# Convolution, value and output-gate projections issued between the units of the attention, with x held in DRAM meanwhile

## What was changed

- The stage "conv" and its barrier are gone, and the vm/om product leaves the gates stage. Both are now 24 "side products" per layer (12 `vo`, 12 `cv`, 8 matmuls of 512 columns each). They are issued in halves of four matmuls between the units of the attention, and use PSUM banks 6 and 7 in turn. The ten modulation slabs of layer 0 and the transposes of the attention's output go the same way.
- Scores are issued two units ahead, not one.
- ScalarE does the evictions of the side products between exponentials. The sigmoid of om and the silu of the convolution become tanh, with the factor 1/2 and `1 + tanh` taken up by the weights and by a VectorE operation; the normaliser of hm takes up the rest (`4 * EPS`). VectorE reads the taps straight from PSUM. GpSimd's product of `sigom` with the norm weights is folded in.
- The results need 43 KB per partition during the attention. They stand where x stood: x is written to DRAM (6.3 MB per core) from the beginning of layer 0 and while layer 0's feed-forward part ends, and is read back after "mpost", ahead of Fourier. x is laid out by blocks of 512 tokens, and all of SBUF by hand.
- `wvo` and `wqk` are loaded before the attention into two of the four weight slots, which stay theirs until it ends. The slabs use the other two.

```diff
-STAGES = ["qkv", "attn", "conv", "gates", "mcore", "mpost", "fourier"]
+STAGES = ["qkv", "attn", "gates", "mcore", "mpost", "fourier"]
+LAG = 2
+def _attention_sides(l):
+    vo = [("vo", (t,), 2) for t in range(TILES)]
+    cv = [("cv", (c, nt), 2) for c in range(4) for nt in range(NT)]
+    seq = vo[0:3] + cv[0:1] + vo[3:6] + cv[1:3] + vo[6:9] + cv[3:4] + vo[9:12] + cv[4:12]
+    (layer 0: a slab after every third)
+    fixed = {5: (0, 0), 6: (0, 1), 9: (1, 0), 10: (1, 1), 50: (2, 0), 51: (2, 1), 52: (2, 2), 53: (2, 3)}
+    halves = [(k, args, n, x) for k, args, n in seq for x in range(n)]
+    span = NU - 4
...
+        while h < len(halves) and h * span // len(halves) <= u:
...
     def pe_attention(self, pe, l):
         scores(0)
+        scores(1)
         for u in range(NU):
-            if u + 1 < NU:
-                scores(u + 1)
-            i, j = UNITS[u]
-            if j == 0 and i % 4 == 0 and i > 0:
-                transposes(i // 4 - 1)
+            if u + 2 < NU:
+                scores(u + 2)
+            if UNITS[u][1] == 0:
+                for it, half in A_SIDE[l][u]:
+                    self.pe_side(pe, l, it, half)
             values(u)
-            if l == 0 and u in ADA_ATT:
-                pe.wait_ge(self.ada_ev, seen["ada"])
-                self.pe_slab(pe, ("ada",) + ADA_ATT[u], banks[7][:, 0:8])
-                seen["ada"] += 1
-        transposes(3)
+            if UNITS[u][1] != 0:
+                for it, half in A_SIDE[l][u]:
+                    self.pe_side(pe, l, it, half)
+        for it in A_TAIL[l]:
+            self.pe_side(pe, l, it, None)
+
+    def pe_side(self, pe, l, it, half):
+        bank = self.banks[it.bank]
+        if half in (0, None) and it.n >= 1:
+            pe.wait_ge(self.s_free[it.bank], it.n)
+        ks = range(8) if half is None else range(4 * half, 4 * half + 4)
...
+        elif it.kind == "vo":
+            for k in ks:
+                mm = pe.matmul(bank[:], lhsT=self.hT[:, k, t * 128:(t + 1) * 128], rhs=wv[:, k, :], start=(k == 0), stop=(k == 7))
+        elif it.kind == "cv":
+            for k in ks:
+                mm = pe.matmul(bank[:], lhsT=wv[:, k, c * 128:(c + 1) * 128], rhs=self.hT[:, k, nt * 512:(nt + 1) * 512],
+                               start=(k == 0), stop=(k == 7))
...
     def act_attention(self, act, l):
+        act.wait_ge(self.d_xs, 16 * (3 + 8 * l))
+        for u in range(max(NU, 1 + max(A_TASKS[l][0]))):
+            if u < NU:
+                exps(u)
+            for what in A_TASKS[l][0].get(u, []):
+                self.act_side(act, l, *what)
...
+    def act_side(self, act, l, kind, *args):
+        if kind == "silu":
+            act.activation(out=self.thc[n % 2][:], in_=src, func=AF.Tanh).then_inc(self.c_th, 1)
+        elif kind == "vo":
+            act.activation(out=self.Vm[:, t, :, 0:64], in_=bank[:, 0:256].rearrange("p (h d) -> p h d", d=64), func=AF.Copy, scale=0.125)
+            act.activation(out=self.thv[t % 2][:], in_=bank[:, 256:512], func=AF.Tanh, scale=0.5).then_inc(self.s_free[it.bank], 1)
+        elif kind == "cv":
+            act.activation(out=dst, in_=bank[:], func=AF.Copy, scale=w1).then_inc(self.c_ev, 1)
...
+    def dve_side(self, dve, l, kind, *args):
+        if kind == "silu":
+            dve.scalar_tensor_tensor(out=self.qkmT[:, c, p * 512:(p + 1) * 512], in0=self.thc[n % 2][:], scalar=1.0, in1=src,
+                                     op0=ALU.add, op1=ALU.mult).then_inc(self.c_km, 1)
...
+                self.tap(dve, o[:, 1:513], a[:, 0:512], w[0])
+                self.tap(dve, o[:, 0:511], a[:, 1:512], w[2], self.s_free[A.bank])
...
 (the queue of SyncE)
+                for nt in range(NT):
+                    sp.dma_start(out=self.xs[:, nt, :, :], in_=self.xT[:, nt, :, :]).then_inc(self.d_xs, 16)
...
+            n = BAR[l, "mpost"]
+            for nt in range(NT):
+                sp.dma_start(out=self.xT[:, nt, :, :], in_=self.xs[:, nt, :, :]).then_inc(self.d_xr[nt], 16)
+            if l + 1 < DEPTH:
+                for j in range(8):
+                    sp.wait_ge(self.y_dv2, 24 * l + 3 * (j + 1))
+                    sp.dma_start(out=self.xs[:, :, j, :], in_=self.xT[:, :, j, :]).then_inc(self.d_xs, 16)
...
 (the gates stage)
-        wv = self.w_view(("wvo", l), 512)
-        self.pe_weight(pe, ("wvo", l))
-        for t in range(TILES):
...
-            for k in range(8):
-                mm = pe.matmul(banks[(6 + t) % 8][:], lhsT=self.hT[:, k, t * 128:(t + 1) * 128], rhs=wv[:, k, :],
-                               start=(k == 0), stop=(k == 7))
```

More of the change, by code:

```diff
@@ L67 @@
 NU = len(UNITS)
-ATR0 = [0, 2, 4, 8, 12]
-ADA_ATT = {8 + 8 * n: (n // 8, (4 + n) % 12) for n in range(10)}
+ADA_A = [(0, 4 + n) for n in range(8)] + [(1, 0), (1, 1)]
 ADA_MEM = {n: (1, 2 + n) for n in range(10)}
-ADA_IDX = {(l, s): 12 * l + s for l in range(DEPTH) for s in range(12)}
+ADA_IDX = {w: n for n, w in enumerate([(0, s) for s in range(4)] + list(ADA_MEM.values()))}
 STEPS = []
@@ L94, with __init__, _side @@
 TR = T + 4
+class Side:
+    def __init__(self, l, kind, args, bank, n):
+        self.l, self.kind, self.args, self.bank, self.n = l, kind, args, bank, n
+ON_BANK = {6: 0, 7: 0}
+LAG = 2
+def _side(l, kind, args, bank):
+    it = Side(l, kind, args, bank, ON_BANK[bank])
+    ON_BANK[bank] += 1
+    return it
+def _attention_sides(l):
+    vo = [("vo", (t,), 2) for t in range(TILES)]
+    cv = [("cv", (c, nt), 2) for c in range(4) for nt in range(NT)]
+    seq = vo[0:3] + cv[0:1] + vo[3:6] + cv[1:3] + vo[6:9] + cv[3:4] + vo[9:12] + cv[4:12]
+    if l == 0:
+        for n, (ll, sl) in enumerate(ADA_A):
+            i = 3 + 3 * n
+            seq.insert(i + 1 if seq[i][0] == "cv" and seq[i][1][1] == 2 else i, ("slab", (ll, sl), 1))
+    fixed = {5: (0, 0), 6: (0, 1), 9: (1, 0), 10: (1, 1), 50: (2, 0), 51: (2, 1), 52: (2, 2), 53: (2, 3)}
+    halves = [(k, args, n, x) for k, args, n in seq for x in range(n)]
+    span = NU - 4
+    out = {u: [] for u in range(NU)}
+    b, h, cur = 6, 0, None
+    for u in range(NU):
+        if u in fixed:
+            out[u].append((_side(l, "at", fixed[u], b), None))
+            b = 13 - b
+        while h < len(halves) and h * span // len(halves) <= u:
+            k, args, n, x = halves[h]
+            if x == 0:
+                if k == "cv" and args[1] == 2:
+                    b = 13 - cur.bank
+                cur = _side(l, k, args, b)
+                b = 13 - b
+            out[u].append((cur, x if n == 2 else None))
+            h += 1
+    tail = []
+    for lt in range(4):
+        tail.append(_side(l, "at", (3, lt), b))
+        b = 13 - b
+    return out, tail
@@ new lines, with _attention_tasks, put @@
+A_SIDE, A_TAIL = [], []
+for _l in range(DEPTH):
+    _a, _t = _attention_sides(_l)
+    A_SIDE.append(_a)
+    A_TAIL.append(_t)
+def _attention_tasks(l):
+    act, dve = {}, {}
+    def put(table, u, what):
+        table.setdefault(u, []).append(what)
+    for u in range(NU):
+        for it, half in A_SIDE[l][u]:
+            if half == 0:
+                continue
+            a = u + LAG
+            if it.kind == "slab":
+                put(dve, a + 1, ("slab", it))
+                continue
+            put(act, a, (it.kind, it))
+            if it.kind == "vo":
+                put(dve, a + 1, ("vo", it))
+            elif it.kind == "cv" and it.args[1] != 1:
+                c, nt = it.args
+                put(dve, a + 1, ("cv", it))
+                for p in ([0] if nt == 0 else [1, 2]):
+                    put(act, a + 3, ("silu", c, p))
+                    put(dve, a + 4, ("silu", c, p))
+    return act, dve
@@ L97, in _weights, with the @@
+A_TASKS = [_attention_tasks(_l) for _l in range(DEPTH)]
+def the(l, kind, *args):
+    return next(it for u in range(NU) for it, _ in A_SIDE[l][u] if it.kind == kind and it.args == args)
 def _weights():
@@ L101, in _weights @@
     for l in range(DEPTH):
-        seq += [("wq", l), ("wkv", l)]
+        seq += [("wq", l), ("wkv", l), ("wvo", l), ("wqk", l)]
         if l == 0:
-            seq += [("ada",) + a for a in ADA_ATT.values()]
-        seq += [("wqk", l), ("wvo", l)]
-        if l == 0:
+            seq += [("ada",) + a for a in ADA_A]
             seq += [("ada",) + a for a in ADA_MEM.values()]
@@ L198, in memory, with persist @@
[L198 to L202, removed]
+        self.base, end = ARENA
+        at = self.at
+        o = 0
+        def persist(name, shape, dt):
+            nonlocal o
+            t = at(name, o, shape, dt)
+            n = (4 if dt == F32 else 2) * int(np.prod(shape[1:]))
+            o += (n + 31) // 32 * 32
+            return t
@@ new lines, in memory @@
+        self.modd = persist("modd", [128, DEPTH, 2, 2, 8], F32)
+        self.scT = persist("scT", [128, 8, 2], BF16)
+        self.cwh = persist("cwh", [128, DEPTH * 12], F32)
+        self.wb = [persist("wb%d" % i, [128, 4096], BF16) for i in range(4)]
```

(136 more changed lines are left out.)

278 lines of the change are left out of this document (150 added, 128 removed).

## The program it belongs to

```python
h = _rmsnorm(x, norm1_g) * (1 + scale1) + shift1      # modulation: silu(c) @ w_ada
z = h @ w_in
qa, ka, va, qm, km, vm, om, gm, fu, bg = split(z)     # 512, 256, 256, 256, 256, 256, 256, 16, 256, 3072
attn = _attend(rope(norm(qa)), keys, vals)            # 8 heads, 4 kv heads x 64; softmax
qm, km = split(silu(_short_conv(concat(qm, km), conv_w)))   # 3 taps along the tokens
hm = _mlstm_bidir(qm, km * 64 ** -0.5, vm, gm, ...)   # gates gm set the decays
hm = sigmoid(om) * _rmsnorm(hm, m_norm_g)
fo = _fourier(fu)
g_a, g_m, g_f = split(sigmoid(bg))
merged = g_a * (attn @ w_pa) + g_m * (hm @ w_pm) + g_f * (fo @ w_pf)
x = x + gate1 * (merged @ w_out)
h2 = _rmsnorm(x, norm2_g) * (1 + scale2) + shift2
fg, fv = split(h2 @ w_ffn_in)
x = x + gate2 * ((silu(fg) * fv) @ w_ffn_out)
```

## Baseline

| | before |
|---|---|
| time, median of 3 runs | 2299.17 us (2298.33 to 2300.71) |
| profiled execution: its own time and its span | 2298.7 us (the span of the slowest core, 3) |
| all cores | 2280.1 to 2298.7 us |
| granted TensorE clock, mean of a core | 0.824 to 0.836 |
| busy, share of the span | PE 80%, PEld 39%, DVE 35%, ACT 33%, POOL 10% |
| chain that ended last | PE 67%, DVE 13%, ACT 9%, issue 5%, DMA 5% |
| HBM | read 207.06 MB, written 8.92 MB |
| DMA in the first slice of 57 us (x and first weights) | 207 GB/s |

### One profiled run, no edit

The page is one execution under the profiler, slowest core; times in us unless marked ns, Lnnn a source line. Parts: engine busy times, 40 slices in busy tenths (PEclk is TensorE's granted clock), DMA queues, the critical chain, the costliest instruction groups (busy, mean ns, idle before and its releaser), DMA issues.

```text
span 2298.7 us, 29517 instructions; the slowest of 8 cores (2280.1 to 2298.7 us)
## 1 busy us (share of the span) xinstructions
PE 1845.5 (80%) x10744; PEld 899.0 (39%) x10744; DVE 798.3 (35%) x1315; ACT 755.4 (33%) x1148; POOL 234.8 (10%) x279
## 2 busy tenths in 40 slices
PE   4465885396799799999974588556689979999999
PEld 3123442164344344444432244224434434444454
DVE  1573015444145351121135710336515435222111
ACT  3625752323122261111134277323322216111111
POOL 1000000152101000000000000012311100000000
PEclk8685557656899899999997755675589989999999
DMA  9604651185644534444530200110064353433471
GB/s 207 96 7 60 89 77 20 19 104 77 83 41 42 74 37 56 55 44 38 55 66 19 28 1 1 21 20 6 1 83 42 35 74 44 55 40 48 43 101 55
DMA packets 215644, 118.62 MB, mean 52 GB/s; under 512 B 103312, under 2 KB 211728, under 8 KB 215504
## 3 DMA queue, kind: packets, MB, share of 16 engines
q0 software_dynamic: 192016, 99.26, 35.7%
q1 hardware_dynamic: 23488, 17.48, 2.7%
HBM read 207.06 MB, written 8.92 MB: 94 GB/s over the span
## 4 chain that ended last, share of the span: by engine, by line
PE 67%; DVE 13%; ACT 9%; issue 5%; DMA 5%; DVEq 1%; POOL 0%; another core or an unknown queue 0%; ACTq 0%; POOLq 0%
PE bank L1084 20%; PE bank L1032 11%; PE bank L1100 10%; PE bank L1024 3%; PE bank L1053 3%; ACT PT_u L1242 3%; PE bank L745 3%; PE bank L731 2%; DMA adab_u<-w_ada 2%; PE bank L807 2%; DMA wb_u<-w_out 2%; PE bank L994 1%; DMA wb_u<-w_in 1%; PE bank L951 1%; PE bank L796 1%
## 5 line engine op out<-in xcount | busy, mean ns | idle before, releaser
L1084 PE MATMUL bank<-hT_u,wb_u 128*128 128x512 bf16 x2112 | 456.2, 379 | 0.0
L1084 PEld LDWEIGHTS bank<-hT_u,wb_u 128*128 128x128 bf16 x2112 | 206.5, 98 | 249.2 <-issue 0.8
L1032 PE MATMUL bank<-hT_u,wb_u 128*128 128x512 bf16 x1152 | 260.2, 383 | 4.2 <-DMA wb_u<-w_in 4.2
L1100 PE MATMUL bank<-hid_u,wb_u 128*128 128x512 bf16 x1056 | 235.4, 379 | 0.0
L1851 DVE TENSOR_TENSOR hid_u<-bank,fsl_u 128x512 bf16<-128x512 f32 x132 | 91.0, 691 | 348.4 <-ACT fsl_u L1411 348.4
L1242 ACT ACTIVATE PT_u<-bank 128x1024 bf16<-128x1024 f32 x176 | 179.4, 1023 | 54.8 <-PE bank L731 49.0
L1411 ACT ACTIVATE fsl_u<-bank 128x512 bf16<-128x512 f32 x132 | 78.6, 597 | 354.8 <-PE bank L1084 353.7
L1032 PEld LDWEIGHTS bank<-hT_u,wb_u 128*128 128x128 bf16 x1152 | 113.5, 99 | 144.1 <-issue 10.8
L1391 ACT ACTIVATE sg_u<-bank 128x512 f32<-128x512 f32 x144 | 85.9, 597 | 237.9 <-PE bank L1032 237.9
L1100 PEld LDWEIGHTS bank<-hid_u,wb_u 128*128 128x128 bf16 x1056 | 103.3, 98 | 119.6
L745 PE MATMUL bank<-Vaug_u,PT_u 128*128 128x65 bf16 x1408 | 106.2, 241 | 35.0 <-ACT PT_u L1242 21.9
(11 more groups left out here) (206 smaller groups left out, 2137.6 us busy)
## 6 DMA issues: line engine op xcount, KB each, us to landing
wb_u<-w_f POOLq DMA_DIRECT2D x44, 512.0 KB, 8.2
wb_u<-w_ada POOLq DMA_DIRECT2D x20, 1024.0 KB, 11.6
wb_u<-w_in POOLq DMA_DIRECT2D x48, 256.0 KB, 7.1
wb_u<-w_f POOLq DMA_DIRECT2D x16, 704.0 KB, 8.6
wb_u<-w_in POOLq DMA_DIRECT2D x8, 1024.0 KB, 10.5
wb_u<-c_dft1k POOLq DMA_DIRECT2D x8, 1024.0 KB, 12.8
xtmp_u<-xin SPq DMA_DIRECT2D x12, 512.0 KB, 8.9
y<-yst_u SPq DMA_DIRECT2D x24, 256.0 KB, 2.3
```

Of the source, the lines that this page charges most:

```text
L1032: mm = pe.matmul(banks[(6 * i + 3 + gi) % 8][:], lhsT=gv[:, k, gi * 128:(gi + 1) * 128], rhs=self.hT[:, k, tok], start=(k == 0), stop=(k = ...
L1084: mm = pe.matmul(banks[(2 * i + gv) % 8][:], lhsT=wv[:, k, c0:c0 + 128], rhs=self.hT[:, k, tok], start=(k == 0), stop=(k == 7))
L1100: mm = pe.matmul(banks[FBANK[g % 5]][:], lhsT=wv[:, k, :], rhs=self.hid[:, k, nt * 512:(nt + 1) * 512], start=(k == 0), stop=(k == 21))
```

## Timing with the edit

Faster: a run takes 4.8% less time than it did.

The changed kernel takes 2189.3 us (three runs, 2186.8 to 2190.7) where the kernel before takes 2299.2 us in the same session: ratio 0.9521, 95% interval 0.9505 to 0.9537, a gain of 110 us. The profiled execution has a span of 2185.0 us on its slowest core (0), all cores 2169.4 to 2185.0, granted clock 0.873 to 0.880. HBM traffic rose to 219.64 MB read and 21.50 MB written, which is x going out and coming back in both layers.

A forecast was written before the change was run, and what follows sets the result against it. The prediction took the kernel to be bound by a row of stages that no engine fills, waiting in line. Its sum was 2299 - 137 - 15 + 24 = 2171 us, with a range of 2142 to 2280.

The forecast's parts named there:

- the two stretches: Convolution stage and value/output-gate products before the gate chain: deleting them saves 47 + 22 us in layer 1, 46 + 22 in layer 0.
- ScalarE's 121 us: Attention, per layer: ScalarE's work, 97.7 + 13.3 + 9.6 us, exceeds TensorE's 94 at full clock; layer 1 takes about 128 us.
- The mixture: Attention: dense 512-column side products among its own matmuls raise TensorE's granted clock from 0.50 for most of the stage.
- Layer 0's attention, 56 us with its convolution stage: Layer 0: the 46 us convolution stage goes, and attention takes about 132 us, 10 less, as modulation slabs hide too.
- The reading back: Reading x back beside weight loads, 6.3 MB per layer: a charge of 12 us.
- the reserve of 12 us for half clock and held-up exponentials: Charge of 12 us for stretches at half clock and side tasks that hold up an exponential.
- -137 - 15 + 24: Whole kernel: 137 us from deleted stretches, 15 from shorter attentions (5 and 10), 24 added as charges.
- the 24 us of charges: Set against the gain: 12 us for reading x back, 12 for half-clock stretches and held-up exponentials.
- The way to the other side: Both attentions: clock stays at half, TensorE needs 188 us each, kernel ends about 2310; slower by over 0.2% had chance 0.11.

## Looking back

### Why the forecast held, and where its steps missed

The main cause of the 110 us: the convolution, value and output-gate products left the path and run beside the exponentials, and scores issued two units ahead let ScalarE run through. Each alone gives less than half of it. Two ahead alone, put into the kernel before, gave 0.981 of its time (2251.1 us). The products inside with scores one ahead gave 0.9801, the slower start included. Both together gave 0.9521. In layer 1, from the first exponential to the gates stage, the four variants took 184.1 (neither), 160.6 (two ahead), 161.6 (inside) and 129.5 us (both): 23.5 and 22.5 us for one alone, 54.6 for both.

- **Deleting the two stretches, 137 us in both layers: right.** The gate stages shortened by 21.6 and 20.5 us where 22 each were expected. With all products put behind the attention they cost 67 us in layer 1, where the old stages took 47 + 22, so the gain lies in where they run and not in the cheaper forms.
- **ScalarE's 121 us were to set the attention, 128 us in layer 1: right, a little long.** It took 124 us with ScalarE busy for 111.1. The work was put 10 us too high and what comes on top of it too low (7 us forecast, 13 measured). With none, half and all of the products inside it took 94, 105 and 124 us, always 7 to 13 above ScalarE's busy time.
- **The mixture was to raise the clock: it rose, but the reason given was half wrong.** The forecast held that the attention's own score and value matmuls never raised it, and that the dense products would. With scores two ahead and no dense product inside, the granted clock was 0.84 to 0.86 on average, in the old kernel as in the new. With dense products and scores one ahead it was 0.91; with both 0.97. The forecast read "never" out of a stage in which TensorE was busy for 104.4 of 133 us at half clock, and passed over the line of the diff that issues scores earlier. That line was priced at nothing, though it is worth 44 us by itself (1.9% of 2300). It cut ScalarE's wait for scores in layer 1 from 20.7 to 2.9 us. How much of the 44 us the clock brings and how much the closed wait is not shown: even at half clock TensorE's 104.4 us of work would fit into about 105 us (an estimate from the stretch before), and the stage took 103.5.
- **Layer 0's attention, 56 us with its convolution stage: 34.2.** Mis-sized by 22 us. Between 11 and 14 of them went to a DMA wait that the change made: four slabs of 1 MB, whose slots come free at the attention's end, run together with the 64 KB of gate weights, which land after 15.9 us instead of 2.7. With the slabs held back the kernel took 2177.3 us. The rest is probably the ten slabs inside the attention, which took 12 us longer than layer 1's (136 and 124 us) where 4 were forecast; the trace shows 9.4 us of slab matmuls and 5.0 us of TensorE waiting for the taps to free a bank, but no run took the slabs out, so this part is argued.
- **The write of x: not in the sum, +21 us at the start, about 13 in the whole kernel.** The forecast priced only the reading back. The write falls into the start, where the DMA engines are full (a DMA share of 1.05 over the first 73 us of the kernel before): the first projection slid from 72.8 to 93.6 us. With the write held back until that projection it started at 72.0, and the kernel took 2173 to 2180 us.
- **The reading back, +12 us, and the reserve of 12 us for half clock and held-up exponentials: neither came.** From the mLSTM core of layer 0 to layer 1's first exponential the two kernels differ by 0.5 us, though 6.3 MB are read there. The three transfers landed within 24.6 us, and the trace shows nothing that waited for them.
- Sum by the same steps: forecast -137 - 15 + 24 = -128; measured on core 3 +20.8 - 3.0 - 34.2 - 21.6 - 0.5 - 54.6 - 20.5 - 2.2 = -115.8. The attentions and gate stages gained 130.9 us where 152 were forecast, and the start lost 20.8 more; against these stand the 24 us of charges that were not due and 5.7 us gained elsewhere. That 2189.3 us came within 18 us of the 2171 forecast is in part luck.
- **The way to the other side (clock stays at half, 2310 us) did not occur**: in layer 1 on core 0 it was half for the first 5 us or so of the attention (0.50 before 1280 us, 0.68 from 1280 to 1285 us) and full from 1285 us on (1.00).

The step about ScalarE leaned on something the diff takes for granted: exponentials and tanh alternate on ScalarE without a table load between them. The Trainium skill, page "ScalarE: Activation LUTs", section "Table sets: the hidden batching unit", lists both in one table set. The trace agrees: in each attention one load of 1.28 us stands before the first exponential, and none before the 24 tanh that follow.

### What to carry to other kernels

When ScalarE sets a stage and TensorE feeds it, let the feeding matmuls run two units ahead before anything else is put between: here it was worth 44 us alone and 64 us once side work stood in the queue (0.9801 less 0.9521). Work that had a stage of its own then fitted beside the exponentials for little more than its ScalarE part: the attention grew by 30 us, ScalarE's work in it by 24. Whatever such a move spills or prefetches has to be timed against the stretches in which DMA is already full, small transfers that gate a stage above all: here two such collisions took about 13 and 12 us back.

### What the runs showed of the hardware

- The granted clock did not follow TensorE's busy share alone. It stayed at 0.50 for the whole of layer 1's attention with TensorE busy for 104.4 of 133 us, and reached 0.86 in the same attention, same matmuls, issued one unit earlier (72.9 busy of 94 us, most of them at full clock). The Trainium skill, page "TensorE: Matmul & The Clock Gate", section "What's actually happening", says that activity releases the throttle; the trace agrees in direction: in the convolution products right behind this attention, which kept TensorE busy without a break, the clock went from 0.50 to 1.00 (1.00 from 1460 to 1475 us).
- With TensorE at full clock and the products behind the attention, seven exponentials ran back to back in 6.53 us, 0.93 us each, where one that follows a wait takes 1.02 us.
- A 64 KB load on SyncE's queue took 2.7 us with no slab load beside it and 15.9 us beside slab loads on GpSimd's queue. The Trainium skill, page "DMA: Bandwidth & Descriptors", section "Queues, rings and completion order", says that the DMA engines take turns between the queues packet by packet. The two numbers fit that: a queue of its own did not shield the small load.
